# A hybrid two-layer encoder on one core: squares added on VectorE, router and rate products in four column groups of TensorE

**Profile.** One profiled execution on the slowest core, in us unless ns is written; L12 is line 12 of the kernel. 1 busy time (PEld: TensorE's weight loads), 2 busy tenths in 40 slices (PEclk: granted clock), 3 DMA queues, 4 the chain that ended last, 5 costly groups with the idle time before them and its releaser, 6 DMA issues.

```text
span 1889.8 us, 21738 instructions
## 1 busy us (share of the span) xinstructions
PE 1718.2 (91%) x8260; PEld 1288.6 (68%) x8260; DVE 890.4 (47%) x1391; ACT 504.8 (27%) x876; POOL 477.8 (25%) x291
## 2 busy tenths in 40 slices
PE   7999987689987999999999699989987999799994
PEld 4778776388875878787444478868884777654443
DVE  2878674654455313522222242779993353312223
ACT  4242234544332200310000220535442122100002
POOL 1434341044313003101000123437562222100001
PEclk9999888799999999979999799999998999799997
DMA  5222800000002342234999523221112221359984
GB/s 210 73 84 89 282 8 1 0 1 2 1 1 89 112 140 83 89 134 175 370 361 368 226 89 111 89 89 45 46 46 89 89 89 45 154 212 364 365 325 156
DMA packets 42977, 250.62 MB, mean 133 GB/s; under 512 B 3984, under 2 KB 8080, under 8 KB 25232
## 3 DMA queue, kind: packets, MB, share of 16 engines
q1 hardware_dynamic: 30448, 202.84, 29.2%
q0 software_dynamic: 7696, 29.36, 4.4%
q10 hardware_dynamic: 4752, 17.30, 2.2%
HBM read 206.50 MB, written 41.42 MB: 131 GB/s over the span
## 4 chain that ended last, share of the span: by engine, by line
PE 77%; DVE 12%; ACT 4%; issue 4%; DMA 1%; POOL 1%; DVEq 0%; ACTq 0%; SPq 0%; POOLq 0%
PE banks L2009 12%; PE banks L292 10%; PE banks L294 10%; PE banks L293 10%; PE banks L2019 6%; PE banks L376 3%; PE banks L395 2%; PE banks L223 2%; PE banks L2034 2%; PE banks L220 1%; PE banks L384 1%; PE banks L2026 1%; PE banks L182 1%; PE banks L1480 1%; PE banks L1626 1%
## 5 line engine op out<-in xcount | busy, mean ns | idle before, releaser
L262 POOL TENSOR_TENSOR w_lo<-ring,w_hi 128x2048 fp32r<-128x2048 f32 x49 | 230.9, 4713 | 579.8 <-DVE w_hi L250 541.1
L292 PE MATMUL banks<-x_hi,w_hi 128*128 128x512 f32 x864 | 349.1, 404 | 19.7 <-DVE x_lo L277 15.3
L294 PE MATMUL banks<-x_hi,w_lo 128*128 128x512 f32 x864 | 341.0, 395 | 0.0
L293 PE MATMUL banks<-x_lo,w_hi 128*128 128x512 f32 x816 | 322.2, 395 | 0.0
L2009 PE MATMUL banks<-ring,proj 128*128 128x512 f32 x512 | 226.4, 595 | 0.0
L292 PEld LDWEIGHTS banks<-x_hi,w_hi 128*128 128x128 f32 x864 | 165.3, 191 | 60.9 <-DVE w_lo L240 16.6
L294 PEld LDWEIGHTS banks<-x_hi,w_lo 128*128 128x128 f32 x864 | 164.8, 191 | 35.2
L293 PEld LDWEIGHTS banks<-x_lo,w_hi 128*128 128x128 f32 x816 | 156.2, 191 | 34.8 <-issue 2.4
L2009 PEld LDWEIGHTS banks<-ring,proj 128*128 128x128 f32 x512 | 94.9, 190 | 109.3 <-issue 107.1
L345 DVE TENSOR_TENSOR proj<-banks,rstd 128x512 f32<-128x512 f32 (+1 forms) x78 | 53.4, 688 | 189.8 <-PE banks L294 166.5
L2110 POOL DMA_INDIRECT proj<-sorted_rows,smalli x16 | 15.5, 971 | 403.3 <-ACTq L1948 399.0
(11 more groups left out here) (430 smaller groups left out, 2900.6 us busy)
## 6 DMA issues: line engine op xcount, KB each, us to landing
ring<-in_wst SPq DMA_DIRECT2D x69, 1024.0 KB, 4.9
ring<-in_moe SPq DMA_DIRECT2D x32, 2048.0 KB, 9.5
ring<-in_moe SPq DMA_DIRECT2D x32, 1024.0 KB, 11.6
sorted_rows<-proj ACTq DMA_DIRECT2D x32, 512.0 KB, 9.3
proj<-sorted_rows SPq DMA_DIRECT2D x28, 512.0 KB, 4.4
sorted_rows<-con POOLq DMA_DIRECT2D x1, 12288.0 KB, 54.7
xT<-in_x SPq DMA_DIRECT2D x4, 512.0 KB, 8.6
proj<-in_wst SPq DMA_DIRECT2D x2, 1024.0 KB, 7.9
```

Source lines behind the costliest of these rows:

```text
L262: nc.gpsimd.tensor_tensor(w_lo[side(b)][:, :], ring[:, b % RING, :], w_hi[side(b)][:, :], ALU.subtract).then_inc(S("w_split"), 1)
L292: nc.tensor.matmul(bk[:, :], wh[:, t, sl], x_hi[:, t, :], start=(t == 0), stop=False)
L293: nc.tensor.matmul(bk[:, :], wh[:, t, sl], low[:, t, :], start=False, stop=False)
L294: mm = nc.tensor.matmul(bk[:, :], wl[:, t, sl], x_hi[:, t, :], start=False, stop=(t == DT - 1))
```

**Starting point.**

| what | us |
|---|---|
| time, median of 3 runs | 1894.85 (1885.63 to 1896.58) |
| time of the profiled execution | 1891.77 |
| its span | 1889.8 |
| TensorE matmul busy | 1718.2 (91%) |
| VectorE busy | 890.4 (47%) |
| ScalarE busy | 504.8 (27%) |
| GpSimd busy | 477.8 (25%) |
| chain that ended last, share of TensorE | 77% |
| products with ones of the norms, L182, busy | 25.0 |
| router products with weights, L1972, busy | 19.3 |
| router products with ones, L1976, busy | 20.6 |
| rate products, L567, busy | 7.0 |

**Computes.**

```python
def rms_norm(x, gain):
    xf = x.astype(F32)
    y = xf * lax.rsqrt(jnp.mean(xf * xf, axis=-1, keepdims=True) + NORM_EPS)
    return (y * gain.astype(F32)).astype(x.dtype)

def deltanet_rwkv_mixer(h, w_in, ...):
    proj = h @ w_in
    ...
    decay_in = p_a[..., 4 * A_WIDTH:4 * A_WIDTH + A_HEADS].astype(F32)
    beta_in = p_a[..., 4 * A_WIDTH + A_HEADS:].astype(F32)
    ...

def hierarchical_moe(h, w_group, b_group, w_expert, b_expert, w1, w3, w2):
    bsz, s, d = h.shape
    x = h.reshape(bsz * s, d)
    group_logits = (x @ w_group + b_group).astype(F32)
    group_prob = jax.nn.softmax(group_logits, axis=-1)
    group_sel = jnp.argmax(group_logits, axis=-1)
    group_gate = jnp.take_along_axis(group_prob, group_sel[:, None], axis=-1)
    expert_logits = (x @ w_expert + b_expert).astype(F32).reshape(-1, N_GROUPS, EXPERTS_PER_GROUP)
    in_group = jnp.take_along_axis(expert_logits, group_sel[:, None, None], axis=1)[:, 0]
    top_p, top_i = lax.top_k(jax.nn.softmax(in_group, axis=-1), TOP_K_IN_GROUP)
    gates = group_gate * top_p / jnp.sum(top_p, axis=-1, keepdims=True)
    expert_id = group_sel[:, None] * EXPERTS_PER_GROUP + top_i
    combine = jnp.einsum('nk,nke->ne', gates, jax.nn.one_hot(expert_id, N_EXPERTS, dtype=F32))
    hid = jax.nn.silu(jnp.einsum('nd,edf->nef', x, w1)) * jnp.einsum('nd,edf->nef', x, w3)
    hid = hid * combine[:, :, None].astype(hid.dtype)
    y = jnp.einsum('nef,efd->nd', hid, w2)
    return y.reshape(bsz, s, d)

def reference(...):
    ...
    for layer in range(DEPTH):
        h = rms_norm(x, norm_mix[layer])
        if layer % 2 == 0:
            e = layer // 2
            mix = deltanet_rwkv_mixer(h, ab_w_in[e], ab_conv[e], ab_a_log[e], ab_dt_bias[e], ab_onorm[e],
                                      ab_shift_mu[e], ab_w0[e], ab_w2[e], ab_a0[e], ab_a2[e], ab_g2[e],
                                      ab_k_k[e], ab_k_a[e], ab_r_k[e], ab_ln_w[e], ab_ln_b[e], ab_w_out[e])
        else:
            o = layer // 2
            mix = hgrn2_mixer(h, c_w_in[o], lower_bounds[layer], c_onorm[o], c_w_out[o])
        x = x + mix.astype(x.dtype)
        xa = memory_cross_attention(rms_norm(x, norm_xattn[layer]), rms_norm(mem, norm_mem[layer]),
                                    xa_wq[layer], xa_wkv[layer], xa_wo[layer])
        x = x + xa.astype(x.dtype)
        ff = hierarchical_moe(rms_norm(x, norm_ffn[layer]), moe_w_group[layer], moe_b_group[layer],
                              moe_w_expert[layer], moe_b_expert[layer], moe_w1[layer], moe_w3[layer],
                              moe_w2[layer])
        x = x + ff.astype(x.dtype)
    return rms_norm(x, norm_final)
```

**Change tried.**

- `norm_pe` makes one product with ones. VectorE first adds the eight tiles of squares into the first (`add_squares_dve`, seven additions), at new places in its program.
- `rates_pe` sends the eight products to four quarters of the bank's partitions (32 weight columns each, of which 8 count and the others are zeros or the columns of neighbours), two per quarter. ScalarE copies the bank out, and `rates_fold_pe` adds the quarters with one product with a constant. The rates now stand ahead of the norm.
- `router_pe` turns its products round: 32 columns of weights are stationary, the 512 tokens move, and channel tile k goes to quarter k % 4. ScalarE copies the bank, four transposes bring tokens to partitions, and VectorE's first routing step adds the four quarters. The squares of tiles 0 to 6 are added by VectorE, so eight products with ones for each layer are left of 32. The calls lie behind block 2 (tiles 0 to 3) and behind block 3 (tiles 4 to 7).
- In layer 1 the first query block goes ahead of the attention's norm product. One wait of GpSimd for its own memset falls away.

```diff
--- before.py
+++ after.py
@@ -45,7 +45,8 @@
 C_ROW = C_IOTA + ITEMS
 C_WTS = C_ROW + 2 * P
 C_EPS = C_WTS + 4
-NCONST = C_EPS + 4
+C_FOLD = C_EPS + 4
+NCONST = C_FOLD + 8
 
 
 _names = [("mix", 16), ("xat", 16), ("mem", 16), ("ffn", 16), ("fin", 8), ("conv", 48), ("alog", 1),
@@ -176,12 +177,20 @@
             step(nc.scalar.activation(work[:, 8, 0:n], bank[7][:, 0:n], ACT.Ln, bias=eps6, scale=1.0 / D))
             nc.scalar.activation(rstd[:, 0:n], work[:, 8, 0:n], ACT.Exp, scale=-0.5).then_inc(S("norm_rstd"), 1)
 
-        def norm_pe(pe, k, n, tiles=range(DT)):
+        ADDS = {0: 0, N_MEM: 7, N_XAT[0]: 14, N_FFN[0]: 21, N_XAT[1]: 27, N_FFN[1]: 34}
+
+        def add_squares_dve(dve, k, n, tiles):
+
             for t in tiles:
-                pe.wait_ge(S("norm_squared"), DT * k + t + 1)
-                mm = nc.tensor.matmul(bank[7][:, 0:n], ones, work[:, t, 0:n], start=(t == 0), stop=(t == DT - 1))
-            if t == DT - 1:
-                mm.then_inc(S("norm_summed"), 1)
+                dve.wait_ge(S("norm_squared"), DT * k + t + 1)
+                if t > 1:
+                    dve.wait_ge(S("norm_added"), ADDS[k] + t - 1)
+                nc.vector.tensor_tensor(work[:, 0, 0:n], work[:, 0, 0:n], work[:, t, 0:n], ALU.add).then_inc(S("norm_added"), 1)
+
+        def norm_pe(pe, k, n):
+
+            pe.wait_ge(S("norm_added"), ADDS[k] + DT - 1)
+            nc.tensor.matmul(bank[7][:, 0:n], ones, work[:, 0, 0:n], start=True, stop=True).then_inc(S("norm_summed"), 1)
 
         def norm_dve(dve, k, src, dst, n, gain):
             dve.wait_ge(S("norm_rstd"), k + 1)
@@ -521,7 +530,7 @@
 
         def delta_prep_act(act, step):
 
-            act.wait_ge(S("a_db"), 3)
+            act.wait_ge(S("a_db"), 5)
             step(nc.scalar.activation(beta8, t8, ACT.Sigmoid))
             step(nc.scalar.activation(z8, t8, ACT.Identity, bias=pc("dt", 0, 8)))
             step(nc.scalar.activation(t8, z8, ACT.Abs))
@@ -557,6 +566,7 @@
         def rates_dve(dve):
 
             gain = gains("mix", 0).unsqueeze(2).broadcast_to([P, DT, 8])
+            nc.vector.memset(small[:, 952:976], 0.0)
             nc.vector.tensor_tensor(wdb, par[:, PC["wdb"]:PC["wdb"] + 64].rearrange("p (k n) -> p k n", k=DT), gain,
                                     ALU.mult).then_inc(S("a_db"), 1)
 
@@ -564,8 +574,14 @@
 
             pe.wait_ge(S("a_db"), 1)
             for k in range(DT):
-                mm = nc.tensor.matmul(bank[6][0:8, :], wdb[:, k, :], xT[:, k, :], start=(k == 0), stop=(k == DT - 1))
+                quarter = slice(32 * (k % 4), 32 * (k % 4) + 32)
+                mm = nc.tensor.matmul(bank[6][quarter, :], small[:, 888 + 8 * k:920 + 8 * k], xT[:, k, :], start=(k < 4), stop=(k >= 4))
             mm.then_inc(S("a_db"), 1)
+
+        def rates_fold_pe(pe):
+
+            pe.wait_ge(S("a_db"), 3)
+            nc.tensor.matmul(bank[6][0:8, :], con[:, C_FOLD:C_FOLD + 8], W[9], start=True, stop=True).then_inc(S("a_db"), 1)
 
         def delta_prep_pe(pe):
             for i in range(N_IN - N_A):
@@ -1430,8 +1446,7 @@
         def hgrn_pool(pool):
 
             pool.wait_ge(S("tile_free1"), 2 + B_KV1)
-            nc.gpsimd.memset(X_keys, 0.0).then_inc(S("zero_set"), 1)
-            pool.wait_ge(S("zero_set"), 1)
+            nc.gpsimd.memset(X_keys, 0.0)
 
             def spread(u):
 
@@ -1649,7 +1664,8 @@
                                               start=(m == 0), stop=(m == 1))
                 mm.then_inc(S("x_out"), 1)
 
-            queries(0)
+            if L == 0:
+                queries(0)
             queries(1)
             scores(0)
             queries(2)
@@ -1746,6 +1762,7 @@
         wts = con[:, C_WTS:C_WTS + 4]
         iota = con[:, C_IOTA:C_IOTA + ITEMS]
         first_rows = con[:, C_ROW:C_ROW + 2 * P]
+        lgT = W[12]
         rcol, lnc = small[:, 952:956], small[:, 956:960]
         more, tmp64b = small[:, 960:976], W[7][:, 0:64].rearrange("p (t e) -> p t e", e=NE)
         chosen, chosen2 = ([W[i][:, :], W[i + 1][:, :]] for i in (8, 10))
@@ -1777,15 +1794,18 @@
 
             for t in range(DT):
                 b, half = first_xa[L] + 12 + t // 2, t % 2
+                if t >= 2:
+                    add_squares_dve(dve, N_FFN[L], T, [t - 1])
                 drain(dve, b, 1, [half], lambda h, i, n, bk: nc.vector.tensor_tensor(xT[:, t, :], xT[:, t, :], bk[:, :], ALU.add))
                 dve.wait_ge(S(f"tile_free{half}"), 2 + b + 1)
                 nc.vector.tensor_scalar(hF[:, t, :], xT[:, t, :], gains("ffn", L)[:, t:t + 1], None, ALU.mult).then_inc(S("norm_done"), 1)
 
         def moe_dve(dve, step, L):
             bge = par[:, PC["bge"] + 20 * L:PC["bge"] + 20 * L + 20]
-            dve.wait_ge(S("m_logits"), 2 * L + 1)
+            dve.wait_ge(S("m_logits"), 3 * L + 2)
+            step(nc.vector.tensor_reduce(lg, bank[5][:, :].rearrange("p (t q n) -> p t n q", q=4, n=32)[:, :, 0:20, :], AX.X, ALU.add))
             dve.wait_ge(S("norm_rstd"), N_FFN[L] + 1)
-            step(nc.vector.tensor_tensor(lg, bank[4][:, 0:80].rearrange("p (t n) -> p t n", n=20), bc3(rcol, 20), ALU.mult))
+            step(nc.vector.tensor_tensor(lg, lg, bc3(rcol, 20), ALU.mult))
             step(nc.vector.tensor_tensor(lg, lg, bge.unsqueeze(1).broadcast_to([P, CH, 20]), ALU.add))
             step(nc.vector.tensor_reduce(gmax, gl, AX.X, ALU.max))
             nc.vector.tensor_tensor(sh, gl, bc3(gmax, 4), ALU.subtract).then_inc(S("m_routed"), 1)
@@ -1809,14 +1829,14 @@
                 step(nc.vector.tensor_tensor(pre[:, t, :], pre[:, t - 1, :], sel[:, t - 1, :], ALU.add))
             nc.vector.tensor_tensor(tot, pre[:, 3, :], sel[:, 3, :], ALU.add).then_inc(S("m_routed"), 1)
 
-            dve.wait_ge(S("m_exp"), L + 1)
+            dve.wait_ge(S("m_exp"), 2 * L + 2)
             step(nc.vector.tensor_reduce(gsum, sh, AX.X, ALU.add))
             step(nc.vector.tensor_scalar(gate1, e2, 1.0, None, ALU.add))
             step(nc.vector.tensor_tensor(gate1, gate1, gsum, ALU.mult))
             step(nc.vector.reciprocal(gate1, gate1))
             step(nc.vector.tensor_tensor(gate2, gate1, e2, ALU.mult))
 
-            dve.wait_ge(S("m_logits"), 2 * L + 2)
+            dve.wait_ge(S("m_logits"), 3 * L + 3)
             ranks, cnt = bank[5][:, 0:64].rearrange("p (t e) -> p t e", e=NE), bank[5][:, 64:80]
             step(nc.vector.tensor_scalar(nblk, cnt, float(P), None, ALU.is_gt))
             for b in range(2, CH):
@@ -1965,19 +1985,27 @@
 
         def router_pe(pe, L, tiles):
 
-            wge = par[:, PC["wge"] + 160 * L:PC["wge"] + 160 * L + 160].rearrange("p (k n) -> p k n", k=DT)
+            base = PC["wge"] + 160 * L
             for k in tiles:
+                quarter = slice(32 * (k % 4), 32 * (k % 4) + 32)
                 pe.wait_ge(S("norm_done"), DT * WHOLE[N_FFN[L]] + k + 1)
+                mm = nc.tensor.matmul(bank[4][quarter, :], par[:, base + 20 * k:base + 20 * k + 32], hF[:, k, :],
+                                      start=(k < 4), stop=(k >= 4))
+            if k < DT - 1:
+                return
+            mm.then_inc(S("m_logits"), 1)
+            pe.wait_ge(S("norm_added"), ADDS[N_FFN[L]] + DT - 2)
+            for i, sq in enumerate((work[:, 0, :], work[:, DT - 1, :])):
+                if i:
+                    pe.wait_ge(S("norm_squared"), DT * N_FFN[L] + DT)
                 for t in range(CH):
-                    lg_mm = nc.tensor.matmul(bank[4][:, 20 * t:20 * t + 20], chunks(hF[:, k, :])[:, t, :], wge[:, k, :],
-                                             start=(k == 0 and t == 0), stop=(k == DT - 1), skip_group_check=True)
-                pe.wait_ge(S("norm_squared"), DT * N_FFN[L] + k + 1)
-                for t in range(CH):
-                    mm = nc.tensor.matmul(bank[7][:, t:t + 1], chunks(work[:, k, :])[:, t, :], ones[:, 0:1],
-                                          start=(k == 0 and t == 0), stop=(k == DT - 1), skip_group_check=True)
-            if k == DT - 1:
-                lg_mm.then_inc(S("m_logits"), 1)
-                mm.then_inc(S("norm_summed"), 1)
+                    mm = nc.tensor.matmul(bank[7][:, t:t + 1], chunks(sq)[:, t, :], ones[:, 0:1], start=(i == 0 and t == 0),
+                                          stop=(i == 1), skip_group_check=True)
+            mm.then_inc(S("norm_summed"), 1)
+            pe.wait_ge(S("m_exp"), 2 * L + 1)
+            for t in range(CH):
+                mm = nc.tensor.transpose(bank[5][:, t * P:t * P + P], lgT[:, t * P:t * P + P], ident)
+            mm.then_inc(S("m_logits"), 1)
 
         def moe_pe(pe, L):
             for t in range(CH):
@@ -2225,7 +2253,10 @@
             act.sem_inc(S("m_y_sent1"), 16)
             act.wait_ge(S("par_in"), 16)
             split_stream_act(act, 0, gains("mix", 0), lambda t: act.wait_ge(S(f"x_in{t // 2}"), 16))
-            norm_act(act, step, 0, xT, T)
+            square_act(act, 0, xT, T)
+            act.wait_ge(S("a_db"), 2)
```

(25 more changed lines are left out.)

**Forecast.** Where the change acts, TensorE was taken to be nearly always busy and on the chain that ends last. Gains of 10.4 + 3.0 + 6.0 + 3.1 + 12.3 + 11.0 = 45.8 us gave 1849 us, range 1834 to 1867.

**Outcome.** The kernel now needs 2.3% less time.

The kernel after takes 1847.51 us (median, 1845.03 to 1848.10) where the kernel before, on the same chips, takes 1891.08 us (1885.63 to 1896.58): a ratio of 0.977, 95% interval 0.9754 to 0.9787. The forecast was 1849 us with a range of 1834 to 1867 us.

The account below looks back on a forecast made before the run.

Parts of the forecast that it names:

- Rates and first norm: First norm's products with ones cut to one, 6.0 us; rate products four at a time plus fold, 4.4 us: 10.4 us gained.
- some 13 us on the groups: Rates and router: if column groups run one behind another, some 13 us less gain, 1862 us.
- Memory norm and layer 0's attention norm: Products with ones cut to one in these two norms, VectorE's additions fitting beside: 3.0 and 6.0 us gained.
- The router: Both layers' router products turned round: 12.3 us gained in layer 0, 11.0 us in layer 1, whose tail is shorter.
- The tail of layer 0: Last projection block to VectorE's first routing operation: 12.1 us before, about 6.2 us after, so 6 us gained.
- where I had put 6.3 us: Layer 0's router products between the projection blocks: 6.3 us come off.
- Layer 1's attention norm: 6.9 us of products fall away, but TensorE then waits for the split stream before the query block: 3.1 us gained.
- The strongest way to be slower: Every stage: longer small-step chain and VectorE's additions hold TensorE back, clock at half: 1905 us; slower by over 1%, chance 0.02.

**Why the prediction was right, and where its terms missed.**

**The main cause.** The kernel became 43.6 us faster (1891.08 to 1847.51 us, ratio 0.977) because the change takes 53.6 us of work from TensorE (1718.2 to 1664.6 us busy), which is on the chain that ends last almost everywhere the change acts. With the one product of each of the four norms made eight times over, VectorE's additions being left in place, the kernel took 1864.95 us for 1847.51 us: seven products more per norm came back as 5.9, 3.0, 6.0 and 3.6 us. So time of TensorE counted one for one in the norms, and the new order of the work was not the reason there. VectorE's 49.7 us of additional busy time cost nothing except at one place.

**Rates and first norm: forecast 10.4 us, measured 10.2 us.** The prediction took two rounds of four products each for the eight rate products. They show 1.85 us for 6.96 us. With all products sent to one column group the chain has the same rate products with 6.98 us, the router's took 14.5 us for 6.3 us in both layers, and the kernel took 1856.01 us. That is 8.5 us more, where the prediction had put some 13 us on the groups. Four groups thus give a factor of 3.8 on the sixteen rate records (6.98/1.85). The Trainium skill, page "TensorE: Matmul & The Clock Gate", section "Why this matters for your kernels", says that outputs at different quarters of the PSUM partitions land in different column groups and run at once, with 2.38 times for three of them; by that rule, the traces here agree, with 3.8 times for four.

**Memory norm and layer 0's attention norm: forecast 3.0 and 6.0 us, measured 3.0 and 6.0 us.** VectorE had room there.

**The router: forecast 12.3 and 11.0 us, measured 15.4 and 12.8 us.** The mechanism was right and its size was short. The tail of layer 0, from the last block to the step of VectorE that follows the new reduction, went from 12.13 to 5.8 us (forecast 6.2 us), that of layer 1 from 10.6 to 5.4 us; it gained less because fewer of its old products had run at half clock. The tails are read from the traces of both kernels; no run put one back alone. From the first to the last product of the four projection blocks, the products between them included, the time fell by 9.1 us in layer 0 (54.4 to 45.3 us) where I had put 6.3 us, and by 7.6 us in layer 1. I had priced the narrow products between the blocks (20 or 1 moving columns) at their own time and had not looked at the blocks behind them. In layer 0 of the kernel before the granted clock was 0.54 and 0.64 (the full level, 2.4 GHz, is 1.00; half, 1.2 GHz, 0.50) for 3.7 and 4.8 us behind each 3.5 us of narrow products, and 1.00 in front. In layer 1 it fell behind the first 3.5 us of them (0.57 for 4.0 us) and stayed at 1.00 behind the second. Two places of 3.5 us gone and 1.1 us of new products in their stead are 5.9 us, so the clock's part is about 3.2 us in layer 0 and 1.7 us in layer 1. With 64 such products put back between the blocks of the kernel after, at four places, the two routers' stretches became 10.2 us longer each for 7.2 us of their own time; the clock fell behind three of the places, to 0.51 behind the first, and the kernel took 1865.24 us. So 3.6 us of narrow products between blocks can cost 1.5 to 3 us more by the clock, but not at every place; what decides that stays open.

**Layer 1's attention norm: forecast a gain of 3.1 us, measured a loss.** This is the step that failed. I had counted 6.9 us of products gone less a wait for the split stream (3.0 us in the trace), but not the two things that follow it. First, behind these 3.0 us of standing, eight products ran at half clock (0.60 to 0.63 us each in the timeline for 0.39 us), some 1.6 us (each starts 0.43 us behind the last instead of 0.23). In the kernel before the eight records of the norm had filled that time and kept the clock at 1.00. Second, VectorE's seven additions (5.46 us) stand ahead of the conversion of the next block's weights, so GpSimd's split of that block ends at 1472.73 us, while TensorE is done with the query block and the norm by 1470.74 us: a wait of 2.04 us. With this norm alone as before, the stretch took 126.5 us for 128.1 us in the kernel after. That puts this part of the change at a cost of 1.5 us instead of a gain of 3.1 us. The sum of its parts agrees: in the run with the norm as before, the products between the blocks take 3.1 us, and those behind the last block fill the same 3.4 us (from the last output product to the first query product) in which TensorE stands in the kernel after. So only 3.1 us are saved, and 1.6 us of half clock, 0.9 us for the norm's own product and 2.0 us of waiting are paid. The kernel took 1845.46 us with the norm as before (1843.11 to 1850.06), which the time alone does not set apart from 1847.51 us. The traces do: from the end of the first output block to the attention's output, three with this part of the change have 110.3 to 110.5 us, the kernel before and the run with the norm as before 108.8 and 108.7 us. With GpSimd's split moved ahead of the additions, its 2.0 us wait was gone, but TensorE waited 1.3 us for the additions and 13 products ran at half clock instead of eight; the kernel took 1848.11 us. The other 1.5 us of the stretch's loss of 3.0 us are no effect of the change: they lie in the first output block, whose 32 records took 17.0 us in the kernel after and 15.6 us in the kernel before, but 15.5 to 15.6 us again in three other runs that keep the change there.

**Why the sum held all the same.** The forecast of 45.8 us stands against 44.9 us of the traces and 43.6 us of the medians. The router gave 4.9 us more than forecast, layer 1's attention 6.1 us less, and the stretches where no gain was forecast varied by 0.6, 0.7, -1.8 and 0.8 us. So the total is closer than its terms were: two misses of opposite sign cancelled, and that was luck. The -1.8 us (experts and layer 1's mixer) stays open: from the end of layer 0's router to layer 1's first output block the kernel before takes 587.4 us, and the six traces of the kernel after and of the runs made from it take 588 to 589 us. The one part of the change that lies there, a wait of GpSimd that fell away, was not put back. A part of the closeness of 1849 to 1847.51 us is also the starting point: the forecast was counted from 1894.85 us, and 45.8 us off the later median of 1891.08 us would have been 1845.3 us.

**The rival that did not come.** The strongest way to be slower was that the longer chain of small steps and VectorE's additions hold TensorE back in every stage. The chain of small steps took 5.8 us in layer 0, less than the 12.1 us that it replaced, and the additions held TensorE back in one stage, by 2.0 us.

**What to carry to other kernels.**

Price a product that TensorE makes by its own time only where TensorE has no wait next to it and the clock stays up; look in the windows behind narrow products and behind gaps, because products that fill a wait cost nothing there and can keep the clock up behind it. Products of 32 or fewer output columns can go to four quarters of the bank at once: with 512 moving columns that made eight of them 3.8 times as fast. When work moves to an engine with room on average, look up which later step of that engine another engine waits for, and what runs beside it.

**What the runs showed of the hardware.**

An addition of two SBUF tiles on VectorE takes 0.69 us, but 5.09 us when it starts while GpSimd's split of two SBUF tiles runs. The timeline of the kernel after in layer 0:

```profile
769.91 4.78 POOL L271 TENSOR_TENSOR w_lo<-ring,w_hi 128x2048 fp32r<-128x2048 f32 x1 [31.90 <-DVE w_hi L259]
770.15 5.09 DVE L188 TENSOR_TENSOR work<-work 128x512 f32<-128x512 f32 x1
```

```profile
1433.86 4.60 POOL L271 TENSOR_TENSOR w_lo<-ring,w_hi 128x2048 fp32r<-128x2048 f32 x1 [1.86 <-DVE w_hi L259]
1437.82 0.69 DVE L361 TENSOR_TENSOR xT<-xT,banks 128x512 f32<-128x512 f32 x1 [4.04 <-PE banks L303]
```

The second pair shows that an addition with one side in PSUM, started while such a split ran, kept its 0.69 us. Five of the 40 additions were held in this way, one in the first norm and two in each router; they account for about 22 of the 48.2 us for which the 40 were busy, a mean of 1.21 us. Exchanging the order in layer 1's attention, split first, made the seven additions take 9.69 us for 5.46 us and gained nothing (1848.11 us). The Trainium skill, page "SBUF — State Buffer", section "SBUF: two separate sides", says that VectorE and GpSimd share a pair of ports, which an instruction with two SBUF inputs on VectorE or one of GpSimd holds to its end while the other waits; by that rule, both pairs of rows agree. For the change this meant that the additions had to stand where TensorE did not wait for them, and in three of four norms they did.
